# A rarely run overflow path on TensorE: four blocks in an inner loop instead of written out, and its count loaded ahead of the first expert

## The chip, the cores and the metric

The kernel runs on one core of a Trainium2 chip. The metric is the device time of one execution in microseconds. All data are float32.

## The reference

Two layers of an encoder trunk over 256 tokens of width 1024. Each layer has an attention mixer and, after it, a mixture of 32 experts. What bears on the change is the second half:

```python
h = modulate(rms_norm(x, g_ffn[l]), sh2, sc2)
x = x + gt2 * grouped_moe(h, w_router, w_gate[l], w_up[l], w_down[l])
...
# grouped_moe: per token the best of 4 groups of 8 experts, and in it the best two
probs = softmax(hf @ w_router)
top_w, top_j = top_k(in_group, 2)
# per expert, over its tokens:
y = (silu(xblk @ w_gate[e]) * (xblk @ w_up[e])) @ w_down[e]
out[token] += y * weight
```

After layer 0's experts comes layer 1's mixer, which begins with an RMS norm over the new x.

## The kernel before

Five engines run programs of their own, ordered by semaphores. SyncE streams all large weights (2 MB each) through a ring of seven slots and, during the experts, two more. TensorE runs the matmuls, ScalarE, VectorE and GpSimd the rest.

Each layer's mixer is written out. Its expert part gives each expert one block of 64 token slots. After routing, TensorE gathers the tokens into expert order (L1500), ScalarE and VectorE copy the gathered chunks out of PSUM (L843, L1206), and GpSimd copies an expert's 64 slots into a small block (L662 for expert 0, L672 for the others). VectorE also writes a small table: where each expert's slots start, and as the last entry the largest count of tokens that any expert got (L1140). Semaphore `s_tab` tells that the table is ready.

TensorE's `expert(e, i)` is a software pipeline: gate and up of expert e (`gate_up`, L1510), combine of expert e-2 (L1543), down of expert e-1 (`down`, L1531), transposes of expert e's hidden block (`hidden_T`, L1519 and L1521). Eight experts are written out (`HEAD`), then a loop `Fori(0, ROUNDS)` of four rounds runs six experts a round, then two calls with e = 32 and 33 drain the pipeline. All of a layer's weights come through the slots in that order; a slot is loaded again when the matmuls that read it have signalled.

An expert with more than 64 tokens does not fit its block. For this there is an overflow path: if the largest count is over `overflow_at` (64), every engine that has a part in it runs all 32 experts again with four blocks of 64 slots each. Each engine loads the count from the table into a register (`value_load`) and branches on it with `If`. TensorE's part starts with four matmuls that clear the accumulators, and then loops over the experts. In that loop the four blocks are written out by a Python loop, each with two `gate_up`, one `hidden_T`, one `down` and one `combine`. The path uses the same helper functions, so its instructions would have the same line numbers as the experts' own; ScalarE's `tanh_gate` (L848) is such a helper too.

After the branch TensorE goes on with layer 1's `norm` (in layer 0) or with the final transposes (L1663, in layer 1). `norm` waits for ScalarE's square of each of eight chunks of x (L731), sums squares with 16 matmul calls (L1276; each call of float32 data is two matmuls and two weight loads in the records), keeps the engine busy with 30 transposes whose result nobody reads (`keep_clock`, L1268) while VectorE takes the inverse root (L954 and after), and broadcasts it (L1284). Then follow the projections (`z`, L1323), each item of weights serving two token tiles. The squares themselves wait for VectorE's residual (L1235), which waits for the last combine.

Of the kernel before, what the change touches and what calls it, by code (L numbers as in the profile page):

```python
# [15 lines left out]
T = 256  # L16
# [9 lines left out]
NE = 32  # L26
# [5 lines left out]
NBLK = T // W  # L32
# [230 lines left out]
def build(nc, x, c, w_ada, b_ada, g_mix, w_in, qn_a, kn_a, qn_b, kn_b, w_pa, w_pb, w_out, g_ffn,  # L263
# [7 lines left out]
    with ctx:  # L271
        def sb(name, shape, dt=F32):
            return ctx.enter_context(nc.sbuf_tensor(name, shape, dt))

        def sem(name):
            return ctx.enter_context(nc.semaphore(name))
# [24 lines left out]
        tables = [sb(f"table{l}", [1, NBLK * NE + 1], I32) for l in range(DEPTH)]  # L301
# [71 lines left out]
        landed = [sem(f"weights_landed{s}") for s in range(NSLOT)]  # L373
# [40 lines left out]
        s_tab = sem("table_ready")  # L414
# [104 lines left out]
        def buffer(it):  # L519
            s = slot[it]  # L520
            return ring[:, s, :] if s < RING else extra[:, s - RING, :]

        def weights_wait(eng, it, more=0):
            eng.wait_ge(landed[slot[it]], more + landing[it])
# [720 lines left out]
        def _(pe):  # L1245
            order = iter(psum_groups())

            def begin(g):
                assert next(order) == g, g
                bank_wait(pe, g)  # L1250
# [251 lines left out]
            def gate_up(g, wt, dst, xb, s):  # L1502

                if isinstance(wt, list):
                    chunk = lambda cc: wt[cc // 4][:, cc % 4, :]
                else:
                    chunk = lambda cc: wt[:, cc * FF:(cc + 1) * FF]
                for cc in range(DC):
                    for half in range(2):
                        ins = pe.matmul(dst[64 * half:64 * half + 64, g * 256:g * 256 + 256], xb[:, cc, :],  # L1510
                                        chunk(cc)[:, half * 256:half * 256 + 256],
                                        start=(cc == 0 and g == 0), stop=(cc == DC - 1), skip_group_check=True)
                if s is not None:
                    ins.then_inc(s, 1)

            def hidden_T(j, s):

                for v in range(2):
                    pe.transpose(bank[HID][:, v * P:(v + 1) * P], hs[:, j, v * P:(v + 1) * P], ident)  # L1519
                for t in range(TT):  # L1520
                    ins = pe.transpose(bank[HID][:, (2 + t) * P:(3 + t) * P], slot_w[:, j, t], ident)  # L1521
                ins.then_inc(s, 1)

            def down(wt, j, s):

                wv = wt.rearrange("p (c n) -> p c n", c=FC)
                for half in range(2):
                    for v in range(2):
                        for out_half in range(2):
                            m = 2 * half + v  # L1530
                            ins = pe.matmul(bank[DOWN][64 * out_half:64 * out_half + 64, :],  # L1531
                                            hx[:, j, v * P + 64 * half:v * P + 64 * half + 64],
                                            wv[:, m, out_half * 512:out_half * 512 + 512],
                                            start=(m == 0), stop=(m == FC - 1), skip_group_check=True)
                ins.then_inc(s, 1)

            def combine(j, s, first, last):

                for k in range(4):
                    for half in range(2):  # L1540
                        cc = 4 * half + k
                        rows = slice(64 * half, 64 * half + 64)
                        ins = pe.matmul(bank[ACC + cc // 2][:, (cc % 2) * T:(cc % 2 + 1) * T], yb[rows, j, k * P:(k + 1) * P],  # L1543
                                        hx[rows, j, 2 * P:2 * P + T], start=(first and cc % 2 == 0), stop=last,
                                        skip_group_check=True)
                ins.then_inc(s, 1)

            def experts(l):
                begin(("MOE", l))
                pe.wait_ge(s_arow, (4, ADA_BATCHES)[l])  # L1550

                def weights(k, e, more):
                    it = (k, l, e)
                    weights_wait(pe, it, more)
                    return buffer(it)

                def expert(e, i):


                    j = e % 2  # L1560
                    more, later = (0, 0) if i is None else (i * 32, i * UNROLL)
                    n = later + (e + NE * l)
                    if e < NE:
                        pe.wait_ge(s_xb, n + 1)
                        for g in range(2):
                            gate_up(g, weights(("wg", "wu")[g], e, more), bank[GU + j], xblk[:, j], (s_gd, s_ud)[g])
                    if e == 1:
                        pe.wait_ge(s_hb, n)
                        pe.wait_ge(s_swe, n)
                        hidden_T(0, s_hd)  # L1570
                    if e >= 2:
                        pe.wait_ge(s_yc, n - 1)
                        combine(j, s_cb, e == 2, False)
                    if 1 <= e <= NE:
                        pe.wait_ge(s_hx, n)
                        down(weights("wd", e - 1, more), 1 - j, s_yd)
                    if 1 <= e < NE:
                        pe.wait_ge(s_hb, n + 1)
                        pe.wait_ge(s_swe, n + 1)
                        hidden_T(j, s_hd)  # L1580

                for e in range(HEAD):
                    expert(e, None)
                with pe.Fori(0, ROUNDS) as i:
                    for j in range(UNROLL):
                        expert(HEAD + j, i)
                for e in (NE, NE + 1):
                    expert(e, None)
                count = pe.value_load(tables[l][0:1, NBLK * NE:NBLK * NE + 1], min_val=0, max_val=T)
                with pe.If(count > overflow_at):  # L1590

                    f = fb[l]
                    for q in range(4):
                        pe.matmul(bank[ACC + q][:, :], ident, wr_sb[:, DC, 0:1].to_broadcast([P, 512]), start=True, stop=False,
                                  skip_group_check=True)
                    pe.sem_inc(f["down"], 1)
                    pe.sem_inc(f["up"], 1)
                    with pe.Fori(0, NE) as e:
                        pe.wait_ge(f["landed"], e * 48 + 48)
                        for b in range(NBLK):  # L1600
                            n = e * NBLK + (b + 1)
                            pe.wait_ge(f["x"], n)
                            gate_up(0, ring[:, 0, :], bank[GU], xblk[:, 0], None)
                            gate_up(1, ring[:, 1, :], bank[GU], xblk[:, 0], f["up"])
                            pe.wait_ge(f["h"], n)
                            pe.wait_ge(f["wsel"], n)
                            hidden_T(0, f["hd"])
                            pe.wait_ge(f["hx"], n)
                            down(ring[:, 2, :], 0, f["down"])
                            pe.wait_ge(f["yc"], n)  # L1610
                            combine(0, f["comb"], False, False)
# [12 lines left out]
            for l in range(DEPTH):  # L1624
# [29 lines left out]
                norm(l, 1)  # L1654
                route(l)
                experts(l)
            for q in range(4):
                g = ("FIN", q)
# [29 lines left out]
```

## Time and profile before

| | |
|---|---|
| median of 3 runs | 1505.85 us (1505.73 to 1509.77) |
| the profiled execution | 1504.84 us |
| its span, first to last instruction | 1503.1 us |
| mean granted TensorE clock | 0.990 of full speed |
| TensorE matmul busy | 1405.0 us (93%) |
| VectorE, ScalarE, GpSimd busy | 399.1, 229.9, 43.7 us |
| moved by DMA | 509.86 MB, mean 339 GB/s |
| instruction packets on queue 8 | 48, 0.79 MB |

A line of the chain of waits says which engine or transfer held the end of the kernel back from when on and for how long. "issue" is time in which an engine waited for nothing that the profile shows. Queue 1 carries the weights; queues 8 and 14 are marked as carrying instructions. The granted clock is given as a share of 2.4 GHz.

### The profile page before, as it was taken

Reading aid. Unit: us, or ns where it says so; the run is one execution under the profiler, and the core shown is the slowest. Engines: PE = TensorE matmul, PEld = TensorE weight load, DVE = VectorE, ACT = ScalarE, POOL = GpSimd, SP = SyncE. Lnnn points to the kernel's source line nnn. Section 1 sums busy time; section 2 is a strip of 40 time slices with the busy share of each in tenths; the row PEclk is TensorE's granted clock in tenths of the full one; section 3 lists DMA queues with packets and bytes.
Section 4 is the critical chain, followed back from the end, with each engine's and each line's share of the span. In section 5 each row is a group of like instructions: output and inputs, shape, how many; then the busy total and the mean of one; then the engine's idle time right before and its main releaser. Section 6 shows DMA issues by size and latency. Waiting matters only on the chain.

```text
span 1503.1 us, 21792 instructions
## 1 busy us (share of the span) xinstructions
PE 1405.0 (93%) x9088; PEld 887.1 (59%) x9088; DVE 399.1 (27%) x1175; ACT 229.9 (15%) x478; POOL 43.7 (3%) x86
## 2 busy tenths in 40 slices
PE   6999999999999989898979999999999999898987
PEld 4546779755555554545555577896555555545454
DVE  1485521511111111111127743233111111111112
ACT  1244510200000000000022443020000000000000
POOL 0000000000000000000000000000000000000000
PEclk9999999999999999999999999999999999999999
DMA  9967885179999999999986655732999999999995
GB/s 351 383 229 275 314 340 215 57 312 417 416 417 416 418 417 419 417 418 417 413 328 255 249 193 200 279 112 85 418 416 418 416 418 417 418 418 418 417 418 213
DMA packets 107427, 509.86 MB, mean 339 GB/s; under 512 B 11616, under 2 KB 14560, under 8 KB 68448
## 3 DMA queue, kind: packets, MB, share of 16 engines
q1 hardware_dynamic: 103920, 507.83, 84.1%
q10 hardware_dynamic: 3440, 1.10, 0.3%
q8 instruction: 48, 0.79, 0.2%
q14 instruction: 19, 0.16, 0.0%
HBM read 507.81 MB, written 1.05 MB: 339 GB/s over the span
## 4 chain that ended last, share of the span: by engine, by line
PE 60%; DMA 27%; SPq 6%; DVE 3%; issue 1%; ACT 1%; ACTq 0%; POOLq 0%; POOL 0%; DVEq 0%
DMA ring<-in_w_up_dram 21%; PE bank L1510 14%; PE bank L1531 8%; PE bank L1396 7%; PE bank L1323 7%; SPq L635 6%; DMA extra<-in_w_up_dram 6%; PE bank L1543 4%; PE bank L1431 4%; PE bank L1412 4%; PE bank L1500 2%; PE bank L1268 2%; PE bank L1276 1%; PE bank L1361 1%; PE bank L1379 1%
## 5 line engine op out<-in xcount | busy, mean ns | idle before, releaser
L1510 PE MATMUL bank<-ring,hT 128*64 128x256 f32 x3392 | 384.6, 381 | 40.8 <-DMA ring<-in_w_up_dram 26.2
L1510 PEld LDWEIGHTS bank<-ring,hT 128*64 128x64 f32 x3392 | 248.0, 137 | 163.2 <-DMA ring<-in_w_up_dram 36.2
L1159 DVE SCALAR_TENSOR_TENSOR work<-work,bank 128x256 f32<-128x256 f32 x64 | 27.0, 421 | 502.6 <-ACT work L848 502.6
L1531 PE MATMUL bank<-ring,work 128*64 128x512 f32 x672 | 153.5, 598 | 0.0
L1543 PE MATMUL bank<-work,hT 64*128 64x256 f32 x1024 | 127.8, 389 | 2.0 <-DVE hT L1165 2.0
L1323 PE MATMUL bank<-ring,hT 128*128 128x512 f32 (+1 forms) x320 | 127.4, 558 | 1.3 <-ACT hT L738 1.3
L1396 PE MATMUL bank<-hT,ring 128*128 128x256 f32 x512 | 118.8, 386 | 0.0
L1165 DVE COPY hT<-bank 128x512 f32<-128x512 f32 x64 | 44.3, 692 | 269.7 <-PE bank L1531 269.7
L1543 PEld LDWEIGHTS bank<-work,hT 64*128 64x128 f32 x1024 | 93.6, 186 | 35.8 <-issue 23.1
L1396 PEld LDWEIGHTS bank<-hT,ring 128*128 128x128 f32 x512 | 96.8, 194 | 13.1 <-issue 0.7
L1323 PEld LDWEIGHTS bank<-ring,hT 128*128 128x128 f32 x320 | 60.8, 192 | 65.9 <-issue 61.8
L848 ACT ACTIVATE work<-bank 128x256 f32<-128x256 f32 x64 | 24.6, 384 | 470.2 <-PE bank L1510 470.2
L1531 PEld LDWEIGHTS bank<-ring,work 128*64 128x64 f32 x672 | 44.5, 136 | 85.9 <-issue 85.9
L1510 PE MATMUL bank<-extra,hT 128*64 128x256 f32 x704 | 80.4, 381 | 14.8 <-DMA extra<-in_w_up_dram 14.8
L852 ACT ACTIVATE work<-bank 128x512 f32<-128x512 f32 x64 | 38.2, 598 | 364.5 <-PE bank L1521 364.5
L1531 PE MATMUL bank<-extra,work 128*64 128x512 f32 x352 | 80.4, 598 | 1.4 <-ACT work L852 1.4
L1510 PEld LDWEIGHTS bank<-extra,hT 128*64 128x64 f32 x704 | 50.4, 137 | 43.0 <-DMA extra<-in_w_up_dram 20.3
L672 POOL COPY hT<-work 128x512 f32 x62 | 38.4, 619 | 783.7 <-PE bank L1510 757.0
L1431 PE MATMUL bank<-work,ring 128*128 128x256 f32 x256 | 60.1, 397 | 0.0
L1431 PEld LDWEIGHTS bank<-work,ring 128*128 128x128 f32 x256 | 59.9, 329 | 0.1
L1412 PE MATMUL bank<-work,ring 128*128 128x256 f32 x256 | 56.5, 380 | 0.0
L927 DVE SCALAR_TENSOR_TENSOR ring<-ring,cond 128x2048 f32<-128x2048 f32 x20 | 46.8, 2350 | 25.1 <-ACT ring L721 25.1
(173 smaller groups left out, 989.2 us busy)
## 6 DMA issues: line engine op xcount, KB each, us to landing
ring<-in_w_gate_dram SPq DMA_DIRECT2D x64, 2048.0 KB, 28.0
ring<-in_w_up_dram SPq DMA_DIRECT2D x42, 2048.0 KB, 28.0
ring<-in_w_down_dram SPq DMA_DIRECT2D x42, 2048.0 KB, 28.2
ring<-in_w_ada_dram SPq DMA_DIRECT2D x24, 2048.0 KB, 12.6
extra<-in_w_up_dram SPq DMA_DIRECT2D x22, 2048.0 KB, 28.1
extra<-in_w_down_dram SPq DMA_DIRECT2D x22, 2048.0 KB, 28.1
ring<-in_w_in_dram SPq DMA_DIRECT2D x32, 1024.0 KB, 9.5
ring<-in_w_out_dram SPq DMA_DIRECT2D x4, 2048.0 KB, 12.8
```

Source lines behind the costliest of these rows:

```text
L635: sp.dma_start(expert_dst(k, buffer(it)), expert_src(k, l, i * UNROLL + e0)).then_inc(landed[slot[it]], 16)
L672: pool.tensor_copy(xblk[:, j], xs[:, :, bass.ds(first, W)]).then_inc(s_xb, 1)
L852: act.activation(hx[:, j], bank[HID][:, :], ACT.Copy).then_inc(s_ready, 1)
L927: dve.scalar_tensor_tensor(wt[:, 0, :], wt[:, 1, :], cond[:, 2 * cp + 1:2 * cp + 2], wt[:, 0, :], ALU.mult, ALU.add).then_inc(s_asum, 1)
L1165: dve.tensor_copy(yb[:, j].rearrange("p (j q) -> p j q", j=4), bank[DOWN][:, :].rearrange("p (q j) -> p j q", j=4)).then_inc(s_copied, 1)
L1323: ins = pe.matmul(ps(g)[:, 0:n], hT[:, cc, t * P:(t + 1) * P], wt[:, cc, :], start=(cc == 0), stop=(cc == DC - 1))
L1396: ins = pe.matmul(ps(g)[:, (m % 2) * T:(m % 2 + 1) * T], wt[:, cc, (m % 4) * P:(m % 4 + 1) * P], hT[:, cc, :], start=(cc == 0), stop=(cc = ...
L1412: ins = pe.matmul(ps(g)[:, u * T:(u + 1) * T], wt[:, k, m * P:(m + 1) * P], yT[:, br, k, :], start=(k == 0), stop=(k == 3))
L1431: ins = pe.matmul(ps(g)[:, u * T:(u + 1) * T], wt[:, k, 512 * (cc // 4) + cc % 4:512 * (cc // 4 + 1):4], gth[:, 0, 4 * half + k, :], start ...
L1510: ins = pe.matmul(dst[64 * half:64 * half + 64, g * 256:g * 256 + 256], xb[:, cc, :], chunk(cc)[:, half * 256:half * 256 + 256], start=(cc ...
L1531: ins = pe.matmul(bank[DOWN][64 * out_half:64 * out_half + 64, :], hx[:, j, v * P + 64 * half:v * P + 64 * half + 64], wv[:, m, out_half * ...
L1543: ins = pe.matmul(bank[ACC + cc // 2][:, (cc % 2) * T:(cc % 2 + 1) * T], yb[rows, j, k * P:(k + 1) * P], hx[rows, j, 2 * P:2 * P + T], sta ...
```

## The change

TensorE's overflow path keeps its loop over the experts, but the four blocks inside are an inner hardware loop, so that one block's instructions stand in the program where four stood. The wait for an expert's weights moves into the inner loop. The register load of the count moves from behind the last expert to ahead of the first, with a wait for the table. The other engines' programs are not touched.

```diff
                         hidden_T(j, s_hd)
 
+                pe.wait_ge(s_tab, l + 1)
+                count = pe.value_load(tables[l][0:1, NBLK * NE:NBLK * NE + 1], min_val=0, max_val=T)
                 for e in range(HEAD):
                     expert(e, None)
                 with pe.Fori(0, ROUNDS) as i:
...
                 for e in (NE, NE + 1):
                     expert(e, None)
-                count = pe.value_load(tables[l][0:1, NBLK * NE:NBLK * NE + 1], min_val=0, max_val=T)
                 with pe.If(count > overflow_at):
...
                     with pe.Fori(0, NE) as e:
-                        pe.wait_ge(f["landed"], e * 48 + 48)
-                        for b in range(NBLK):
+                        with pe.Fori(0, NBLK) as b:
                             n = e * NBLK + (b + 1)
+                            pe.wait_ge(f["landed"], e * 48 + 48)
                             pe.wait_ge(f["x"], n)
                             gate_up(0, ring[:, 0, :], bank[GU], xblk[:, 0], None)
                             gate_up(1, ring[:, 1, :], bank[GU], xblk[:, 0], f["up"])
```

## Rows read from the trace of the kernel before

**Rows 1.** The page's groups: line, engine, operation, tiles, count, busy us, mean ns, idle before.

```profile
L848 ACT ACTIVATE work<-bank 128x256 f32<-128x256 f32 x64 | 24.6, 384 | 470.2 <-PE bank L1510 470.2
```

**Rows 2.** The chain of waits, one expert of layer 0: start us, us, what, records.

```profile
363.71 7.06 PE bank L1510 x64
370.77 1.93 PE bank L1543 x16
372.70 3.58 PE bank L1531 x16
376.28 0.37 PE bank L1519 x2
```

**Rows 3.** The chain of waits, end of layer 0 and start of layer 1.

```profile
756.80 2.02 PE bank L1543 x16
...
759.36 3.17 ACT hT L731 x8
...
764.13 2.90 PE bank L1276 x12
767.03 3.19 issue
770.23 4.02 PE bank L1276 x20
774.24 3.27 PE bank L1268 x30
...
779.34 20.85 PE bank L1323 x48
```

**Rows 4.** The list of waits of TensorE: us in total, times, longest.

```profile
PE bank L1276 <- issue: 8.5, 2, 5.3
```

**Rows 5.** DMA queues from 500 to 757: packets, MB, share; the only queue listed.

```profile
q1 hardware_dynamic: 19628, 107.03, 101.9%
```

**Rows 6.** DMA queues from 757 to 771, the line of queue 8.

```profile
q8 instruction: 2, 0.03, 1.0%
```

**Rows 7.** DMA queues from 860 to 1000, the line of queue 8.

```profile
q8 instruction: 6, 0.10, 0.3%
```

**Rows 8.** Stretches: window, length, busy (records) per engine, clock, DMA share, GB/s.

```profile
764.00:771.00 7.00, 3.68 (x18) 3.62 (x19) 0.00 (x0) 0.00 (x0) 0.00 (x0) 0.74 1.05 395
779.00:800.00 21.00, 21.00 (x52) 9.32 (x50) 11.81 (x46) 5.80 (x12) 0.00 (x0) 1.00 0.42 156
860.00:1000.00 140.00, 140.00 (x721) 115.73 (x720) 43.90 (x124) 37.72 (x98) 0.53 (x1) 0.99 0.53 201
1000.00:1040.00 40.00, 38.37 (x236) 28.40 (x236) 20.78 (x85) 7.55 (x17) 2.72 (x9) 1.00 0.12 50
```

**Rows 9.** DMA queues from 1480 to 1491, the line of queue 8.

```profile
q8 instruction: 1, 0.02, 0.8%
```

**Rows 10.** DMA queues from 1491 to 1493, the line of queue 8.

```profile
q8 instruction: 1, 0.02, 4.3%
```

**Rows 11.** The chain of waits, the second norm of layer 0.

```profile
262.98 3.57 PE bank L1276 x32
```

**Rows 12.** The chain of waits, end of layer 1.

```profile
1493.00 3.23 DVE xT L1235 x8
...
1496.37 2.49 PE bank L1663 x16
```

**Rows 13.** The timeline ahead of layer 0's expert 0: start, us, instruction, [idle before].

```profile
303.41 0.69 DVE L1206 COPY work<-bank 128x512 f32<-128x512 f32 x1 [2.74 <-PE bank L1500]
...
304.70 1.52 PE L1510 MATMUL bank<-ring,hT 128*64 128x256 f32 x12 [1.33 <-POOL hT L662]
305.06 0.62 POOL L672 COPY hT<-work 128x512 f32 x1 [0.61 <-issue]
```

**Rows 14.** The timeline of SyncE's DMA issues, the first two items of layer 1.

```profile
722.58 27.24 SPq L560 DMA_DIRECT2D ring<-in_w_in_dram  x4
```

**Rows 15.** DMA issues from 757 to 764: count, KB each, median us to landing.

```profile
ring<-in_w_in_dram SPq DMA_DIRECT2D x2, 1024.0 KB, 17.4
```

## The prediction

> **What bounds the kernel now.** I asked first whether the edited code runs at all. The page's list of groups has ScalarE's gate activation at 64 executions [rows 1], one for each expert of each layer. The overflow path calls the same helper on the same line, so it would have added 128 a layer. The branch was skipped in both layers. The inner loop never executes here, and only two things can move the time: the register load that changes place, and the amount of code that TensorE jumps over.
>
> Then I read the chain of waits from the start. In the first half of each layer's experts TensorE sets the pace, with 64 matmuls of gate and up, 16 of combine, 16 of down and 4 for the transposes per expert [rows 2]. Later the weight transfers do. Neither is touched. What stands out is the seam after layer 0's last expert [rows 3]. The last combine ends at 758.82. ScalarE squares the new x from 759.36 to 762.53. The mean-square matmuls of the next norm (L1276), which could start on the first square, start at 764.13, do 12 of 32, stop for 3.19 us at 767.03, resume at 770.23 and end at 774.24. In the list of waits these two stops, 8.5 us in all, are the only ones of TensorE that are put down to "issue" [rows 4]: no semaphore explains them.
>
> The DMA view by stretches does. Queue 8 carries instructions. From 500 to 757 the core's only traffic is weights, with no packet of queue 8 [rows 5], though TensorE goes round its expert loop in that time. Between 757 and 771 there are two [rows 6], one for each stop. So TensorE waits there for its own code. Elsewhere the code comes in time.
>
> **How the code lies.** From 860 to 1000 six packets came, 0.10 MB [rows 7], while TensorE recorded 721 matmuls and 720 weight loads [rows 8]. That is 240 a packet; with the waits and register steps that leave no record, I take 250 instructions.
>
> The Trainium skill ("Runtime: NRT & Kernel Launch", section Instruction fetch mechanics) gives blocks of 16 KiB, 256 instructions, fetched one after another ahead of the engine, and a stall for a taken branch whose target lies outside a window of two blocks. The packet size agrees. The window does not agree for backward branches: an expert loop of 6 x 200 records is nearly five packets long and no packet came while it turned [rows 2, 5]. By the window of the Trainium skill the changed skip needs no fetch, the same as I find below from rows. The section also prefers unrolled code to runtime control flow; for a loop that is not entered, that costs nothing.
>
> The skipped path before: four slot blocks, each with the same helper calls as an expert, 100 matmuls and 100 weight loads [rows 2], plus 16 for the four clearing matmuls and some 15 waits and register steps: about 830. After the jump TensorE got through 12 matmuls, the same number of weight loads and a wait or two before it stopped again [rows 3]. So the target lies 26 before the end of its packet, and the branch 856 before that end. With 250 a packet that is 3.4 packets: the branch stands about 100 before the end of a packet, P, and its target in the third after it, P+3. Of these only P+1 had been fetched. That it had is what layer 1's seam suggests: a packet came between 1480 and 1491, while the experts' tail still ran [rows 9], and the next only at the jump, between 1491 and 1493 [rows 10].
>
> **The change part by part.**
>
> *The inner loop.* It is written once, so the skip is 16 + 200 and about 25 for waits and two loops: 240. The target is then 140 behind the end of P, inside P+1, with about 110 instructions of P+1 left. It stays in P+1 for any skip between 100 and 350, so my miscount would have to exceed 100. P+1 is there, so the first stop goes. The mean-square matmuls follow ScalarE: last square 762.53, then the four matmuls of the last chunk at 3.57/32 = 0.112 us [rows 11], 0.45, and 0.02 for the signal: 763.00 in place of 774.24. **Gain 11.24 us.**
>
> The second stop: P+2 is asked for when TensorE enters P+1, at 758.82 at the latest. The like request before, made as TensorE resumed in P+3 at 764.13, let it go on at 770.23, 6.1 us later [rows 3]. So P+2 is there at about 764.9. Of the 110 left in P+1, 65 are the mean square; 45 more, clock-keeping transposes after it (L1268), last at 3.27/30 = 0.109 us for a pair [rows 3] until 765.4. Should P+2 be later than that, only these transposes wait: the broadcast after them came 3.28 us behind the mean square before (774.24 + 3.27 + 0.01), so 766.3 now. If the cover is missing, each us beyond is lost.
>
> *The moved load.* It leaves the end of the layer, where ScalarE's squares hide it now. In layer 1 nothing is gained there anyway: the final transposes (L1663) at 1496.37 follow VectorE's residual, 1493.00 + 3.23 [rows 12]. It arrives ahead of expert 0, behind the wait for free PSUM banks. The wait for the table adds nothing, since VectorE signals the table before the slot copies that free the banks. The banks are free when VectorE's last slot copy ends, 303.41 + 0.69 = 304.10; expert 0's first matmul starts at 304.70, after GpSimd's copy [rows 13]. So 0.60 us of cover. No row shows TensorE's load. GpSimd did its own load of the same table, with a wait and the issue of a copy, within 0.61 us [rows 13]. The bounds are 0 (it fits under the cover) and 0.61 a layer; the nearest row says it just fits, so I take 0.1, 0.2 us in all. What queues behind it are expert 0's 64 matmuls, and behind these the release of the first weight slots. The register kept over the loops costs no instruction.
>
> *The moved wait on `landed`* lies inside the skipped code: nothing.
>
> *What the earlier norm meets.* It must not run into unlanded weights or be given back later. Both weight items of the first two projections were issued by 749.82 [rows 14]; transfers issued at that time landed 17.4 us later [rows 15], so by 767.2. The first projection starts 5.10 behind the mean square (779.34), now at 768.1, and the second 7 later. After 779 DMA is 42% busy, and from 1000 to 1040 12% [rows 8]: the mixer is not short of transfers. The transfers of layer 1's experts that bind later start with slots that TensorE frees, so they shift with it. A lower clock also goes: TensorE was granted 0.74 of 2.4 GHz from 764 to 771 [rows 8], time spent partly at 1.2 GHz; it is inside the 11.24.
>
> Sum: -11.24 + 0.2 = -11.04. The profiled execution took 1504.84 (span 1503.1, 1.74 around it), which becomes 1493.8; against the median of the runs, 1505.85, it is **1494.8**.
>
> **The rivals.**
>
> *One fetch remains.* Every taken branch discards what was fetched ahead, so the jump still waits until 764.13, and only the second stop goes, as more than 64 instructions of the packet are left. The mean square then takes 3.57 from 764.13, ending at 767.70: gain 6.54 - 0.2, **1499.5**. For it: the loop proves only that code already run is kept. Against it: the packet between 1480 and 1491 was fetched ahead [rows 9]. The window of the Trainium skill's section speaks against it too.
>
> *Nothing moves.* The gap is the register load and branch themselves, or layer 1 gives the 11 us back to its transfers: **1505.9**. For it: the load precedes the gap in time. Against it: two packets, one at each stop, the second long after the branch; and DMA's slack in the mixer.
>
> *Slower: layer 1's loop falls badly.* About 590 places fewer lie before it, so its 1,200 records may cross another packet edge and straddle six packets where they had five. If TensorE holds no more than five, each of three back edges fetches. A stop of 764.13 - 759.78 = 4.35 us (from the first of eight squares, 3.17/8 after 759.36), followed by one of 3.19, is 7.5 us. All three come to 22.6 and cost more than the 11.04: 1494.8 + 22.6 = **1517**; two back edges already decide it. For it: the end of what TensorE holds is not seen. Against it: between loop and branch lie a down and two combines, 96 records, so layer 0's loop ends some 200 before the end of P and by this count already straddles six packets, with none refetched [rows 5]; and where transfers bind, part of a stop is covered.
>
> **How the numbers follow.** Chances: both stops gone 0.77; one fetch remains 0.10; nothing moves 0.08; slower 0.05. A measurement of this kernel tells about 0.3%, 4.5 us, from no change. The first two cases lie below that line: faster 0.87, same 0.08, slower 0.05. The likeliest case's own range is 1493 (profiled-run base, no cost of the load) to 1497 (load at 0.61 twice, a us lost on P+2). To leave out no more than 2 in 10 the range reaches to the one-fetch case with half a microsecond for its load: 1493 to 1500.
>
> **What would show it.** Right: L1276 of layer 1 starts within 0.5 us of ScalarE's first square and runs without a stop; the list of waits has no "issue" on it; queue 8 has no packet within 1 us ahead of its start, and it has about 2 packets fewer in all (the code is 1,180 places, 4.7 packets, shorter, but some of the skipped ones were never fetched); every later stage begins 11 us earlier; the final transposes still follow VectorE. Wrong: a stop of 1 us or more at L1276, a gap above 1 us before expert 0, packets of queue 8 during layer 1's loop, or a wait for weights at L1323.

## The result and the profile after

The median is 1500.72 us (7 runs, 1500.1 to 1501.49) against 1505.73 before (7 runs, 1503.02 to 1509.77): a ratio of 0.9969, 95% interval 0.9956 to 0.9981. The kernel got faster by about 5 us. I had forecast 11 us and a range of 1493 to 1500; the time lies just outside it.

The page of the kernel after (span, and the queue of instructions):

```profile
span 1499.7 us, 21792 instructions
...
q8 instruction: 45, 0.74, 0.2%
```

The same number of recorded instructions ran, so the path is skipped as before; three packets of code fewer were fetched (48 before). The chain of waits of the kernel after, at the seam from layer 0 to layer 1, answers to [rows 3]:

```profile
760.23 2.02 PE bank L1543 x16
...
762.79 0.42 ACT hT L731
...
763.35 3.81 PE bank L1276 x32
767.16 3.27 PE bank L1268 x30
...
772.25 20.85 PE bank L1323 x48
```

Both stops are gone. From the start of the last combine to the end of the mean square it took 17.44 us before (756.80 to 774.24) and takes 6.93 now (760.23 to 767.16): 10.51 us won. Two packets of code still come here, but after the mean square has begun and while TensorE works. This is the line of queue 8 from 764 to 772; from 757 to 764 that queue is not listed:

```profile
q8 instruction: 2, 0.03, 1.6%
```

But the whole span is only 3.4 us shorter (1503.1 to 1499.7). The list of waits of TensorE after shows where to look (compare [rows 4]):

```profile
PE bank L1276 <- ACT hT L731: 2.3, 2, 1.1
PE bank L1510 <- issue: 2.1, 1, 2.1
PE bank L1510 <- POOL hT L662: 2.0, 1, 2.0
```

The norm now waits for ScalarE alone. The first matmul of an expert part (L1510) has a pause of 2.1 and 2.0 us. The timeline ahead of expert 0 of layer 0 answers to [rows 13]:

```profile
304.21 0.69 DVE L1206 COPY work<-bank 128x512 f32<-128x512 f32 x1 [2.74 <-PE bank L1500]
...
305.86 0.61 POOL L672 COPY hT<-work 128x512 f32 x1 [0.61 <-issue]
...
306.29 6.01 PE L1510 MATMUL bank<-ring,hT 128*64 128x256 f32 x38 [2.12 <-issue]
```

From VectorE's last copy (304.90) to the first matmul there are 1.39 us, against 0.60 before. The chain of waits after shows the delay at both layers, and what came behind it in layer 0:

```profile
305.26 1.03 issue
306.29 15.72 PE bank L1510 x128
...
1034.55 0.91 issue
1035.46 14.04 PE bank L1510 x128
```

The same 128 matmuls of the first two experts take 15.72 us in layer 0 and 14.04 in layer 1 (14.04 and 14.03 before). The view by stretches gives the reason; its clock column is the last but two (the expert start in layer 0, then two places in layer 1's mixer and routing):

```profile
306.00:316.00 10.00, 9.71 (x75) 7.54 (x77) 0.38 (x1) 0.38 (x1) 0.63 (x2) 0.83 0.30 101
808.00:818.00 10.00, 8.09 (x29) 3.70 (x28) 9.11 (x39) 1.61 (x6) 0.00 (x0) 0.83 1.04 414
1014.00:1024.00 10.00, 10.00 (x43) 6.79 (x43) 5.52 (x22) 0.60 (x1) 0.29 (x2) 0.83 0.00 1
```

In each of these three TensorE was granted 0.83 of 2.4 GHz on average: for about a third of the 10 us it ran at 1.2 GHz. The kernel before has 1.00 in the same three places. Comparing the starts and ends of the same instructions in the two traces gives the balance of the profiled pair; a half-clock stretch costs 1.5 to 1.7 us in it:

| where | us |
|---|---|
| all that comes ahead of expert 0 of layer 0, most of it in the first 70 us | +0.8 |
| expert 0 of layer 0, the load (0.24 to 1.03 of issue) | +0.8 |
| half clock behind it, at 307 | +1.7 |
| the rest of layer 0's experts | +0.2 |
| the seam | -10.5 |
| half clock at 812, in layer 1's projections | +1.6 |
| half clock at 1017, in layer 1's routing | +1.5 |
| expert 0 of layer 1, the load (0.31 to 0.91) | +0.6 |
| sum; the span | -3.3; -3.4 |

### The profile page after: what moved, and what is told of

It is laid out like the page before. It is cut to its first block, busy times and chain, and to the rows that moved or that the text cites. A ratio compares the mean times of both kernels' runs of the same rounds, so it can differ in the third digit from the quotient of the medians.

```text
span 1499.7 us, 21792 instructions
## 1 busy us (share of the span) xinstructions
PE 1407.1 (94%) x9088; PEld 887.2 (59%) x9088; DVE 398.8 (27%) x1175; ACT 229.9 (15%) x478; POOL 43.7 (3%) x86
## 4 chain that ended last, share of the span: by engine, by line
PE 61%; DMA 28%; SPq 6%; DVE 3%; issue 1%; ACT 1%; DVEq 0%; ACTq 0%; POOLq 0%; POOL 0%
DMA ring<-in_w_up_dram 21%; PE bank L1510 14%; PE bank L1531 8%; PE bank L1323 7%; PE bank L1396 7%; SPq L635 6%; DMA extra<-in_w_up_dram 6%; PE bank L1543 4%; PE bank L1431 4%; PE bank L1412 4%; PE bank L1500 2%; PE bank L1268 2%; PE bank L1361 1%; PE bank L1276 1%; PE bank L1379 1%
## 5 line engine op out<-in xcount | busy, mean ns | idle before, releaser
L1510 PE MATMUL bank<-ring,hT 128*64 128x256 f32 x3392 | 386.3, 383 | 42.4 <-DMA ring<-in_w_up_dram 26.4
L1510 PEld LDWEIGHTS bank<-ring,hT 128*64 128x64 f32 x3392 | 249.1, 137 | 165.3 <-DMA ring<-in_w_up_dram 36.4
L1323 PE MATMUL bank<-ring,hT 128*128 128x512 f32 (+1 forms) x320 | 128.8, 562 | 1.3 <-ACT hT L738 1.3
L1323 PEld LDWEIGHTS bank<-ring,hT 128*128 128x128 f32 x320 | 61.4, 194 | 67.2 <-issue 63.1
L1510 PE MATMUL bank<-extra,hT 128*64 128x256 f32 x704 | 80.4, 381 | 14.8 <-DMA extra<-in_w_up_dram 14.8
L1510 PEld LDWEIGHTS bank<-extra,hT 128*64 128x64 f32 x704 | 50.5, 137 | 43.0 <-DMA extra<-in_w_up_dram 20.3
```

Source lines behind the costliest of these rows:

```text
L1323: ins = pe.matmul(ps(g)[:, 0:n], hT[:, cc, t * P:(t + 1) * P], wt[:, cc, :], start=(cc == 0), stop=(cc == DC - 1))
```

## The experiments

All ratios are to the kernel before, run beside each on the same chip. Its median varied from 1503.95 to 1505.73, so kernels of different groups are compared by what they win against it. e1 to e4 and e9 to e11 ran on one chip, e5 to e8 on another.

| kernel | median us | before | ratio, 95% interval |
|---|---|---|---|
| e1, inner loop alone | 1495.12 | 1503.95 | 0.9937, 0.9923 to 0.9950 |
| e2, early load alone | 1509.26 | 1503.95 | 1.0029, 1.0018 to 1.0040 |
| e3, loop, load behind the gather | 1494.50 | 1503.95 | 0.9934, 0.9920 to 0.9948 |
| e4, two blocks written out | 1501.16 | 1503.95 | 0.9979, 0.9970 to 0.9988 |
| e5, the change, pause filled | 1497.62 | 1504.54 | 0.9958, 0.9945 to 0.9971 |
| e6, the change, two loads | 1503.70 | 1504.54 | 0.9993, 0.9985 to 1.0002 |
| e7, no path on TensorE | 1494.68 | 1504.54 | 0.9932, 0.9919 to 0.9944 |
| e8, load behind the gather alone | 1508.18 | 1504.54 | 1.0020, 1.0009 to 1.0031 |
| e9, the change, 1.1 us shift | 1501.47 | 1504.32 | 0.9977, 0.9968 to 0.9987 |
| e10, the change, 2.2 us shift | 1500.63 | 1504.32 | 0.9972, 0.9961 to 0.9983 |
| e11, inner loop alone, 1.1 us shift | 1495.66 | 1504.32 | 0.9935, 0.9915 to 0.9955 |

**The two halves of the change.** e1 keeps the inner loop and leaves the load where it was:

```diff
+                        with pe.Fori(0, NBLK) as b:
+                            n = e * NBLK + (b + 1)
+                            pe.wait_ge(f["landed"], e * 48 + 48)
```

> The inner loop alone; the count is loaded behind the last expert as before. Theory A (the seam is worth what it showed in the profile after, 10.5 us, and the early load costs 0.8 and 0.7 us at the two expert starts, with a half-clock stretch of 1.7 us behind the first): 1505.7 - 10.5 = 1495.2, up to 1498 if half-clock stretches fall on other places; expert 0 starts within 0.3 us of GpSimd's copy; the first mean-square matmul of layer 1 still follows ScalarE's first square, since the load needs about 1.3 us and has 3.0 us between the last result copy and that square. Theory B (the earlier norm makes layer 1's mixer longer, so that part of the seam is always given back): the mixer is some 3 us longer than before here too, 1498 to 1499. Theory C (the load at the end was part of the stop): the mean square starts 1 us or more behind the first square, 1497.

e2 is the other half: the wait and the load ahead of expert 0, the blocks written out.

```diff
+                pe.wait_ge(s_tab, l + 1)
+                count = pe.value_load(tables[l][0:1, NBLK * NE:NBLK * NE + 1], min_val=0, max_val=T)
                 for e in range(HEAD):
                     expert(e, None)
```

> The early load alone; the four blocks stay written out. Theory A: both stops at the seam stay as they were (8.5 us of issue, two packets of queue 8), and the two expert starts are 0.8 and 0.7 us later, with or without a half-clock stretch of 1.7 us behind each: 1507 to 1510, slower than before. Theory B (the load costs nothing, the loss after lies in the mixer): 1505.7. Theory C (the load at the end was part of the first stop): the first stop gets 1 us shorter and the sum is zero, 1505.7 to 1506.5.

The chain of waits of e1, at expert 0 of layer 0 and at the seam:

```profile
305.45 14.04 PE bank L1510 x128
...
757.73 2.02 PE bank L1543 x16
...
760.86 3.81 PE bank L1276 x32
764.67 3.27 PE bank L1268 x30
```

6.94 us from the last combine to the end of the mean square, as in the change, and 14.04 at the experts. 1495.1 is theory A's number. Theory B falls: the mixer gives nothing back (e1 is 9.6 us ahead of the kernel before at the first projection, 769.76 against 779.34, and 9.8 at the end). C falls too: the load at the end is hidden once the stop is gone.

The chain of waits of e2 at the seam:

```profile
759.83 2.02 PE bank L1543 x16
...
762.40 3.17 ACT hT L731 x8
765.56 0.95 issue
766.51 2.90 PE bank L1276 x12
769.42 2.92 issue
772.34 4.43 PE bank L1276 x20
776.77 4.01 PE bank L1268 x30
```

Both stops stayed and the time rose by 0.29%, as A said. The first stop did get shorter, 3.7 us behind the first square against 4.35, so C was right that the load was part of it, but that did not pay for the expert starts and the clock. The traced run, the slowest of e2's seven, has half-clock stretches near 307, 770, 822 and 1028. With the path written out, moving the load is a loss.

**Can the load be had for nothing?** e3 has the loop, and the load two lines earlier:

```diff
             def experts(l):
+                pe.wait_ge(s_tab, l + 1)
+                count = pe.value_load(tables[l][0:1, NBLK * NE:NBLK * NE + 1], min_val=0, max_val=T)
                 begin(("MOE", l))
```

> The inner loop, and the load ahead of the experts as in the change, but placed before the wait for free banks, right behind the gather matmuls have been issued. Theory A: the load now runs while the gather matmuls still work, so the gap before expert 0 is 1.3 us as before the change, no half-clock stretch is added by it, and the time is that of the inner loop alone, 1495 to 1498. Rival (the load makes TensorE drain or holds its queue wherever it stands): a gap of about 1 us appears among the gather matmuls or before expert 0, 1497 to 1500.

The list of waits of TensorE in e3:

```profile
PE bank L1510 <- POOL hT L662: 2.7, 2, 1.3
```

The pauses at the two expert starts are back to 1.3 us each, and the time is that of e1. What cost was the load's place behind the wait for free banks, where nothing is left to cover it. e8 moves the load to that place and leaves the blocks written out.

> The four blocks written out as before, the load moved to behind the gather matmuls. Theory A (the load is free there, and at the end it was only a small part of the first stop): the time before, 1503 to 1506, both stops there, the first perhaps 1 us shorter. Rival (moving the load out of the seam pays by itself): 1500 to 1502.

Neither theory holds: 1508.2 is 0.2% slower than before, with an interval that excludes no change. The chain of waits of e8 at the seam:

```profile
758.02 3.17 ACT hT L731 x8
761.19 0.74 issue
761.92 2.09 PE bank L1276 x12
764.01 3.93 issue
767.94 4.43 PE bank L1276 x20
```

The first stop is 0.9 us shorter, the second 0.7 longer, and the clock was at half for longer: 0.57 on average from 762 to 774 (0.72 before), and 0.83 near 819 and 1024, where before it had been full. Its pauses at the expert starts are 1.3 us, as before. So the load's place costs nothing at the experts here. At the first projection e8 is 1.5 us ahead of the kernel before (777.80 against 779.34), at the end 2.5 behind; the two stretches, at 1.5 to 1.7 us each, would make most of that. Why the clock fell there no run shows.

**How the stop hangs on the distance.** e4 writes two blocks out in an inner loop of two; the load is at the end, as in e1.

```diff
+                        with pe.Fori(0, NBLK // 2) as b2:
+                            for u in range(2):
+                                n = e * NBLK + (b2 * 2 + (u + 1))
```

> Two blocks written out in an inner loop of two rounds; the load at the end as before. The skip is about 440 places, so by the packet count the target lies some 340 behind the end of P, in P+2, with about 160 left there. Theory A (code is held in packets, one ahead): exactly one stop returns, one packet of queue 8 between the last combine and the first mean-square matmul, start near 4.4 us behind the first square, the 32 matmuls of the mean square without a stop: 4.7 us above the inner loop alone, 1500 to 1503. Rival (the cost grows with the length of the skipped code): half of the former stops, two short ones or a start 2 us late, 1498 to 1500. Rival (any skip under the engine's store is free): no stop, 1495 to 1498.

The chain of waits of e4 at the seam:

```profile
756.11 2.02 PE bank L1543 x16
...
758.67 3.17 ACT hT L731 x8
761.84 1.53 issue
763.37 5.44 PE bank L1276 x32
```

One stop, 5.3 us long in its list of waits, and the 32 matmuls in one piece: what the count of packets said, a target in P+2. It cost 6.0 us against e1 (medians), 1.3 more than forecast, since the clock was also lower in the mean square (5.44 us against 3.81). In the traces the seam takes 12.7 us in e4 and 6.9 in e1. With some 240 places skipped there is no stop (e1), with 440 one, with 830 two: the stops come by whole packets. By the Trainium skill ("Runtime: NRT & Kernel Launch", Instruction fetch mechanics) a taken branch waits for a fetch where its target lies outside the window of two blocks. For this jump forward the runs agree: by the packet count e1's target lies in the next block and e4's in the one after it.

e7 leaves TensorE's load, branch and path out altogether.

> TensorE's overflow path left out: no load, no branch, no skipped code (the path is not run on these inputs, so the output does not change; a larger count could not be served). Theory A (with the inner loop alone the seam costs nothing more): the time of the inner loop alone, 1493 to 1497, and the mean square 3.1 us behind the start of the last combine. Rival (a load and a branch still cost something at the seam when the code is there): up to 1 us less.

At 1494.7 it equals e1 and e3 within the intervals: with the inner loop the skipped path costs nothing that can be measured.

**What the early load costs, and the clock behind it.** e6 adds a second load ahead of the count's:

```diff
+                pe.value_load(tables[l][0:1, NBLK * NE - 1:NBLK * NE], min_val=0, max_val=SLOTS)
```

> The change with a second register load (of another table entry) ahead of the count's. It sizes the load. Theory A (a load holds TensorE's queue for about 1.3 us, from the last bank's release at 304.90 to the first weight load at 306.26 in the change): expert 0 starts about 1.3 us later than in the change in both layers, a pause of 3.3 us, 2.5 us in all: 1503. Rival (the price is a fixed one of stopping the queue, and a second load is cheap, as GpSimd's 0.6 us would say): 0 to 0.6 us later each, 1501 to 1502.

The timeline of e6, TensorE's first matmuls of each expert part:

```profile
307.06 1.31 PE L1510 MATMUL bank<-ring,hT 128*64 128x256 f32 x6 [2.78 <-POOL hT L672]
...
1036.50 2.87 PE L1510 MATMUL bank<-ring,hT 128*64 128x256 f32 x18 [2.62 <-POOL hT L672]
```

Pauses of 2.78 and 2.62 against 2.12 and 2.00: a second load adds 0.66 and 0.62, the rival's upper end and half of A's 1.3. Against the kernel before, e6 wins 0.8 us where the change won 5.0, so it lost more than these 1.3 us; its trace has a further half-clock stretch at 1038, behind the second expert start.

e5 puts `keep_clock(l, 14)` ahead of the wait and load of the change.

> The change with 14 idle transposes (L1268) issued between the wait for free banks and the load, so that TensorE's array works while its sequencer loads the count. Theory A (two separate costs at an expert start: the load's delay of 0.7 to 0.8 us, and behind it in layer 0 a half-clock stretch of 1.7 us that the longer pause brings on): expert 0 of layer 0 starts as late as in the change, but its first 128 matmuls take 14.0 us in place of 15.7; 1.7 us less than the change's 1500.7, 1499. Rival (the half-clock stretch at 307 falls there in any case): 15.7 us stays, 1500.7 or a little more.

The chain of waits of e5:

```profile
302.94 1.72 PE bank L1268 x14
304.66 13.96 PE bank L1510 x128
```

13.96 us: no half-clock stretch behind a start that is even later (2.2 us behind VectorE's last copy, since the transposes themselves hold it up). Against the kernel before, e5 wins 6.9 us and the change 5.0: 1.9 more, where 1.7 was forecast. So the pause of 2.1 us brings the clock down at 307, and work in it keeps the clock up. Every kernel with the load behind the bank wait and nothing to fill it (the change, e2, e6, e9, e10) has the stretch at 307; none of the others has it.

**The two other half-clock stretches.** e9 and e10 add idle transposes behind the broadcast of layer 1's norm to the change, e11 adds those of e9 to e1:

```diff
-                keep_clock(l, WARM[1])
+                keep_clock(l, WARM[1] + (0, 10)[l == 1 and w == 0])
```

> The change with 10 more idle transposes behind the broadcast of layer 1's first norm, 1.1 us of work that shifts all that follows. It asks what the three half-clock stretches of the change that the inner loop alone lacks (307, 812, 1017) hang on. Theory A (the one at 307 follows from the load's pause; those at 812 and 1017 are light stretches that exist in every kernel of this case, and whether the clock falls in them hangs on when they come): the stretch at 307 stays, at least one of the others goes or moves, and the time is 1500.7 + 1.1 less 1.7 for each that is gone: 1498.4 to 1501.8. Rival (they too are a lasting effect of the early load): all stay where they were, 1501.8.

> The same with 20 transposes, 2.2 us. Theory A: the stretch at 307 stays; those at 812 and 1017 come, go or move in another way than with 10; 1500.7 + 2.2 less 1.7 for each that is gone, 1499.5 to 1502.9. Rival: all stay, 1502.9.

> The inner loop alone with the 10 transposes of 1.1 us at the same place. Theory A (when a light stretch comes decides): this one, which has no load ahead of the experts, may now show half-clock stretches near 807 or 1011 that the inner loop alone lacked: 1495.1 + 1.1, plus 1.7 for each, 1496.2 to 1499.6. Rival (only the early load brings those stretches): none beside the one in the attention part, 1496.2.

The stretches of e9, the same three windows and one more:

```profile
305.00:315.00 10.00, 9.00 (x68) 6.90 (x70) 0.64 (x3) 0.09 (x1) 0.61 (x1) 0.83 0.24 75
808.00:818.00 10.00, 8.09 (x34) 4.18 (x33) 9.18 (x37) 2.06 (x6) 0.00 (x0) 1.00 1.04 415
1014.00:1024.00 10.00, 10.00 (x39) 5.69 (x40) 5.53 (x22) 1.19 (x2) 0.71 (x3) 1.00 0.00 1
1030.00:1040.00 10.00, 8.03 (x54) 5.59 (x54) 1.72 (x5) 0.00 (x0) 1.05 (x2) 0.83 0.08 15
```

e1 and e11, near the same places in layer 1, first e1:

```profile
805.00:815.00 10.00, 8.08 (x34) 4.23 (x33) 9.17 (x37) 2.12 (x6) 0.00 (x0) 1.00 1.04 416
1008.00:1018.00 10.00, 9.77 (x55) 6.75 (x54) 6.93 (x32) 0.60 (x1) 0.24 (x1) 1.00 0.00 1
```

and e11:

```profile
805.00:815.00 10.00, 8.09 (x36) 4.48 (x35) 9.21 (x35) 2.85 (x6) 0.00 (x0) 1.00 1.04 412
1010.00:1020.00 10.00, 10.00 (x46) 6.91 (x44) 5.57 (x26) 0.60 (x1) 0.24 (x1) 0.83 0.00 1
```

With 1.1 us of added work the stretch at 812 is gone, the one at 1017 is gone too, and one has come at 1034, at expert 0 of layer 1. With 2.2 us (e10) 812 is gone and 1017 is back. e11, with no load ahead of the experts, got the stretch near 1015 that e1 did not have. e7, with neither load nor path on TensorE, has one there too, as have e3 and e5. This is e7's line:

```profile
1008.00:1018.00 10.00, 10.00 (x41) 7.14 (x41) 5.44 (x21) 0.60 (x1) 0.47 (x2) 0.83 0.00 1
```

And e8 has one near 819 with no pause added at the experts. So neither place needs the load's pause, and a shift of a microsecond is enough to bring such a stretch or take it away. What decides it the runs do not settle, and each kernel was traced once. The medians tell less: e9 and e10 lie in theory A's ranges, but 1501.5 for e9 is also near its rival's 1501.8; e11's 1495.7 (four runs, the slowest of them traced) lies below what either theory gave.

## Why the prediction was wrong

*The path is not run; the two stops are code fetches; the target after is in P+1 and P+2 comes in time.* The runs bear this out: without the skipped code (e7) or with a short skip (e1) the stops are gone, and e4 confirms the packet count from the other side.

*Gain at the seam 11.24.* The mechanism was right, the size 0.7 too large: 10.51. I let the mean square end 0.47 us behind ScalarE's last square. But its 32 matmuls take 3.81 us, longer than ScalarE's 3.17 for the squares, so they are set by their own pace from the first square on; the 3.57 of [rows 11] was already longer.

*What the earlier norm meets.* Right: no wait for weights at L1323, and the mixer as such gives nothing back (e1).

*The moved load, 0.1 us a layer.* This is the step that failed first. It cost 0.8 us on the path in layer 0, above the bound of 0.61 that I had taken from GpSimd, and 0.6 in layer 1. I counted the 0.60 us between the free banks and the first matmul as cover for it and had no row for TensorE's load. e6 sizes a second load at 0.62 to 0.66. Whether the first takes 1.3 us with half of it covered, or 0.65 with no cover, the runs do not tell apart. The sign "a gap above 1 us before expert 0" could not tell either, as the kernel before already had 1.33.

*And what is late next.* The same step went on to the clock, and there it had nothing. I named the 64 matmuls queued behind the load and stopped there. The pause before them grew from 1.33 to 2.12 us and the clock fell behind it: 1.7 us more (e5). The prediction spoke of the clock only where the change would raise it.

*The sum and the range.* They held no term for half-clock stretches elsewhere. Two came in layer 1, 3.1 us in the profiled pair, and e9 to e11 show that such stretches come and go with a shift of a microsecond; that the moved load brought these two is not shown. So of the 7.6 us by which the span fell short of the forecast, the seam makes 0.7, the load 1.2, the clock behind it 1.7, the clock in layer 1 3.1, and the rest lies ahead of the seam. Without the moved load and these stretches the gain would have been nearer the forecast, though still below its 11.24: e1 won 8.8 us against the runs beside it, and its span is 9.8 shorter than that of before. The spans of the change and e1 differ by 6.4 (1499.7 and 1493.3): 1.4 of load, 1.7 at 307 and 3.1 at 812 and 1017 make 6.2 of it.

## What to carry to other kernels

Code that never runs can still cost: a skip that lands beyond the packet fetched ahead stops the engine, here twice at one seam, 8.5 us in all. Look for waits put down to "issue" right behind a branch and for packets of the instruction queue there, and bring the target near by rolling the skipped code into a loop. A register load is not free where the engine has no queued work to cover it; put it where the engine still has some, as e3 does. e3 (1494.5) and e1 (1495.1), which leave the path in place, are as fast as e7, which leaves it out. What the inner loop costs when the path is entered no run shows.

## What the runs showed of the hardware that was not expected

- A pause of 1.3 us ahead of expert 0 left TensorE's clock at 2.4 GHz in all seven kernels that had it. One of 2.1 to 2.8 us was followed by 1.2 GHz in layer 0 in all five kernels that had it unfilled. In layer 1 a pause of 2.0 us was so in e9 but not in the change (14.04 us for 128 matmuls), e2 and e10.
- An expert loop of 1,200 records, nearly five packets, turned without a packet fetched also in the kernel after (queue 8 has none from 500 to 757 and from 1205 to 1470), where layer 1's loop, by the count of places, lies elsewhere among the packets. The rival of a refetching loop did not come up.
- One register load ahead of expert 0 cost TensorE 0.6 to 0.8 us on the path, and nothing that shows where gather matmuls were still queued (e3).
